# Merged attention: VectorE takes a tile's compressed scores one unit later and gates the compressed output behind the unit's output

### What is the reference?

```python
def compressed_attention(q, kc, vc):
    s = jnp.einsum('bhgtd,bhcd->bhgtc', q, kc).astype(jnp.float32) * scale
    p = jax.nn.softmax(jnp.where(valid, s, NEG_BIG), axis=-1)
    p = jnp.where(valid, p, 0.0)
    o = jnp.einsum('bhgtc,bhcd->bhgtd', p.astype(vc.dtype), vc)
    return o, p
...
    o_cmp, p_cmp = compressed_attention(nq, kc, vc)
    sel_idx = select_blocks(p_cmp)
    o_slc = selected_attention(nq, k_slc, nkv[3], sel_idx, nsa_slopes)
    o_win = window_attention(nq, k_win, nkv[5], nsa_slopes)
    o_nsa = g[0] * o_cmp + g[1] * o_slc + g[2] * o_win
```

### Which lines change?

Step F of every tile moves from offset 0 to offset 1, so from the end of VectorE's list for unit u to that of unit u + 1, where G and F now stand directly behind the output of unit u - 1 and ahead of the biased minima. The other steps keep their places.

```diff
-    OFFSET = {"S": 0, "F": 0, "F2": 1, "E": 2, "N": 3, "I": 4, "I2": 4, "I3": 5, "T": 5, "O": 6, "Z": 7, "G": 7}
+    OFFSET = {"S": 0, "F": 1, "F2": 1, "E": 2, "N": 3, "I": 4, "I2": 4, "I3": 5, "T": 5, "O": 6, "Z": 7, "G": 7}
...
+            def steps(u, *todo):
+                for step, work in todo:
+                    c = at(step, u)
+                    if c is not None and (step not in ("I", "I2", "I3") or c >= 4):
+                        work(c)
+
             for u in issue[0]:
                 bias_min(u)
             for u in range(NU):
                 if u >= 2:
                     output(u - 2)
+                steps(u, ("G", gated), ("F", front))
                 for n in issue[u + 1]:
                     bias_min(n)
-                for step, work in (("G", gated), ("F", front), ("F2", front2), ("N", norm), ("I", importance),
-                                   ("I2", blocks), ("I3", ranking)):
-                    c = at(step, u)
-                    if c is not None and (step not in ("I", "I2", "I3") or c >= 4):
-                        work(c)
+                steps(u, ("F2", front2), ("N", norm), ("I", importance), ("I2", blocks), ("I3", ranking))
             output(NU - 2)
             output(NU - 1)
```

### What does the profiler show before the change?

One profiled execution on the slowest core, in us unless ns is written; L12 is line 12 of the kernel. 1 busy time (PEld: TensorE's weight loads), 2 busy tenths in 40 slices (PEclk: granted clock), 3 DMA queues, 4 the chain that ended last, 5 costly groups with the idle time before them and its releaser, 6 DMA issues. The chain is left out here.

```text
span 2719.6 us, 34490 instructions
## 1 busy us (share of the span) xinstructions
PE 2520.6 (93%) x12812; PEld 2097.8 (77%) x12812; DVE 1396.1 (51%) x3016; ACT 1033.5 (38%) x2381; POOL 199.4 (7%) x205
## 2 busy tenths in 40 slices
PE   8999988999978799989989998896999999999998
PEld 6888777989867688866678887664878888888887
DVE  5244247757788742168827531687563133232235
ACT  4222216656765332168722332444342122131222
POOL 2000001000000112012100001440000000000000
PEclk9999989989999899999999999897999999999999
DMA  4111220000000440100021231003431111111123
GB/s 149 34 46 54 90 64 1 1 1 2 1 1 1 163 138 32 36 10 22 26 72 48 96 124 70 1 1 131 138 111 39 55 50 47 47 50 47 47 65 136
DMA packets 105078, 153.04 MB, mean 56 GB/s; under 512 B 35408, under 2 KB 49872, under 8 KB 104912
## 3 DMA queue, kind: packets, MB, share of 16 engines
q1 hardware_dynamic: 96464, 125.67, 14.9%
q0 software_dynamic: 3840, 12.59, 1.2%
q10 hardware_dynamic: 4608, 12.58, 1.2%
HBM read 121.44 MB, written 29.36 MB: 55 GB/s over the span
## 5 line engine op out<-in xcount | busy, mean ns | idle before, releaser
L202 PE MATMUL banks<-mhT,mmwhi 128*128 128x512 f32 x1024 | 316.0, 390 | 3.8 <-ACT qsq L3147 2.8
L193 PE MATMUL banks<-mmwhi,fT 128*128 128x512 f32 x1024 | 315.7, 390 | 3.7 <-ACT qsq L3147 3.7
L193 PE MATMUL banks<-g1whi,hT 128*128 128x512 f32 (+1 forms) x1024 | 303.8, 380 | 8.3 <-ACT gates L428 2.9
L177 DVE TENSOR_TENSOR mmwlo<-mmwraw,mmwhi 128x512 fp32r<-128x512 f32 x144 | 97.2, 690 | 368.8 <-ACT mmwhi L172 368.8
L172 ACT ACTIVATE mmwhi<-mmwraw 128x512 fp32r<-128x512 f32 x144 | 89.3, 629 | 412.1 <-DMA mmwraw<-in_w_down 207.8
L193 PEld LDWEIGHTS banks<-mmwhi,fT 128*128 128x128 f32 x1024 | 191.8, 188 | 45.2 <-ACT qsq L3147 5.4
L202 PEld LDWEIGHTS banks<-mhT,mmwhi 128*128 128x128 f32 x1024 | 191.6, 188 | 45.3 <-ACT qsq L3147 4.1
L193 PEld LDWEIGHTS banks<-g1whi,hT 128*128 128x128 f32 x1024 | 188.4, 189 | 45.7 <-issue 4.2
L202 PE MATMUL banks<-mhT,mmwlo 128*128 128x512 f32 x512 | 199.3, 389 | 0.0
L193 PE MATMUL banks<-mmwlo,fT 128*128 128x512 f32 x512 | 199.3, 389 | 0.0
L193 PE MATMUL banks<-g1wlo,hT 128*128 128x512 f32 (+1 forms) x512 | 193.9, 379 | 0.0
(11 more groups left out here) (430 smaller groups left out, 5125.6 us busy)
## 6 DMA issues: line engine op xcount, KB each, us to landing
mmwraw<-in_w_up SPq DMA_DIRECT2D x64, 256.0 KB, 2.7
mmwraw<-in_w_down SPq DMA_DIRECT2D x64, 256.0 KB, 2.6
g1wraw<-in_w_in SPq DMA_DIRECT2D x56, 256.0 KB, 2.6
g3wraw<-in_w_in SPq DMA_DIRECT2D x40, 256.0 KB, 2.6
qx<-x_scratch SPq DMA_DIRECT2D x16, 512.0 KB, 6.6
xt<-in_x SPq DMA_DIRECT2D x8, 512.0 KB, 5.2
z_scratch<-zst POOLq DMA_DIRECT2D x16, 256.0 KB, 4.0
cw<-in_cmp_w SPq DMA_DIRECT2D x2, 2048.0 KB, 9.7
```

What stands on the lines that cost most here:

```text
L177: self.nc.vector.tensor_tensor(self.lo[n][:, c], self.raw[n][:, c], f32(self.hi[n][:, c]), ALU.subtract)\
L193: ins = self.nc.tensor.matmul(out, l, r[:, c], start=k == 0 and i == 0, stop=k == self.nk[j] - 1 and i == 2)
L202: ins = self.nc.tensor.matmul(out, l[:, col], r, start=k == 0 and i == 0, stop=k == self.nk[j] - 1 and i == 2)
```

### What were the times without the change?

| | before |
|---|---|
| median of 3 runs, us | 2722.64 (2716.48 to 2725.02) |
| profiled execution, us | 2721.21 |
| its span, us | 2719.6 |
| mean granted TensorE clock | 0.966 |
| TensorE matmul busy, us (share of the span) | 2520.6 (93%) |
| VectorE busy, us (share) | 1396.1 (51%) |
| ScalarE busy, us (share) | 1033.5 (38%) |
| TensorE busy in 440 to 500 us, granted clock | 56.69 of 60, 0.97 |
| TensorE busy in 500 to 560 us, granted clock | 57.19 of 60, 0.89 |
| TensorE busy in 560 to 625 us, granted clock | 60.51 of 65, 0.89 |
| TensorE busy in 625 to 760 us, granted clock | 128.61 of 135, 0.97 |
| granted clock in 510 to 522, 530 to 540 and 540 to 548 us | 1.00 each |

### What happened to the run time?

The kernel now needs 0.79% less time.

| | before | changed |
|---|---|---|
| median of 4 runs, us | 2719.93 (2716.48 to 2725.02) | 2699.96 (2694.35 to 2702.91) |
| ratio to before, 95% interval | | 0.9921 [0.9901, 0.9942] |
| span of the profiled execution, us | 2719.6 | 2698.5 |
| TensorE matmul busy, us | 2520.6 | 2506.4 |
| mean granted clock | 0.966 | 0.97 |

The kernel became 20.0 us faster. TensorE, VectorE, ScalarE and GpSimd run as many instructions in both; VectorE is busy for 1396.1 us before and 1396.2 us after. No work was saved, only idle time and clock.

A forecast was written before the change was run, and what follows sets the result against it. TensorE was taken to set the pace in merged attention, 440 to 740 us. Waits of 7.3 us plus 13.2 us of low clock made at most 20.5 us; 18 us expected back gave 2705 us, range 2698 to 2717.

The forecast's parts named there:

- The stalls: Merged attention, TensorE waiting for the bank of an output behind VectorE's wait for compressed scores: five waits, 7.3 us, return.
- The clock: Matmuls right behind each TensorE wait run at half speed; 13.2 us return, the fifth place taken like the fourth.
- the low clock is paid in full: TensorE stays busy through the slow stretches behind its five waits, so all 13.2 us of lost clock count.
- The sum: Whole change: at most 20.5 us can return, 18 us expected, as some goes to shorter waits TensorE reaches sooner.
- The early tiles: The first three tiles of merged attention have no TensorE wait for the output's bank and gain nothing.
- VectorE's idle time stays: VectorE's wait for compressed scores, 4.16 us in tile 4, keeps its length, with nothing TensorE needs behind it.
- The way to a slower kernel: Work ahead of the biased minimum delays an exponential; three early tiles lose 4.1 us each, five keep theirs: 2735 us; slower 0.04.

### Why was the prediction right, and where it was off?

The main cause of the 20.0 us: one instruction of VectorE, a unit's output, no longer stands behind the wait for the compressed scores, so that TensorE's matmuls no longer stand for its output bank and no longer run at a low clock after it. Moving the compressed scores alone gave 2703.74 us against 2721.33 us before; moving the gating alone gave 2721.92 us, which is nothing; and five idle stretches of TensorE put into the changed kernel by hand brought it back to 2718.65 us. The profiled executions say the same of the stage by itself. From the first compressed scores to the last unit's output it took 295.2 us before, 275.4 us with both moves, 277.2 us with the scores moved alone, 296.5 us with the gating moved alone, and 294.9 us with the idle stretches put in.

- **The stalls.** Predicted: five waits of TensorE for an output bank, 7.3 us in all, go. They went: the five waits are not in the trace after, and the matmuls that had them show 0.3 us of idle time in all, for ScalarE.
- **The clock.** Predicted: 13.2 us of low clock right behind the stalls are given back, with the last stall's share taken like its neighbour's. By the stretches of the trace before it was 13.7 us; in the trace after, the granted clock is 1.00 from 522 to 630 us. The half-speed matmuls are seen directly: 16 of them took 3.67 us behind the first stall, where the granted clock was 0.50 (522.16 to 525.50 us), and 1.90 us without a stall. This is the larger part of the gain, and the ratio of 1.93 is close to that of the two levels, 2.4 and 1.2 GHz; a granted share of 0.58 over 8 us then means that most of the stretch ran at the lower one. The Trainium skill, "TensorE: Matmul & The Clock Gate", Part 1 (The HAM clock gate), states that the engine's clock is at either half or full rate by how busy it has lately been; the 3.67 and 1.90 us agree. "Right behind" was true of the first three stalls only. Behind the fourth the granted clock stayed at 1.00 for 1.8 us and was 0.56 from 597.00 to 600.90 us; behind the fifth it stayed at 1.00 for at least 1.2 us and was 0.57 from 617.00 to 620.50 us.
- **That the low clock is paid in full**, since TensorE stays busy through it. Borne out: the total busy time of TensorE fell by 2520.6 - 2506.4 = 14.2 us with the same 12812 matmuls, close to the 13.7 us of clock. The other 6.9 us of the 21.1 us between the spans are idle time. With the stalls put back by hand the busy time rose again to 2520.2 us.
- **The sum.** Predicted: 18 us of at most 20.5 come back. Measured: 20.0 us between the medians, with an interval of 15.8 to 26.9 us, so the medians alone can't tell 18 from 20. The traces show 19.1 us between the first stall and the end of the stage, so little had to be taken off: TensorE's waits on ScalarE grew by 1.3 us (2.6 to 3.9), and the new ones, of 0.44 and 0.58 us, stand in stretches at 1.00. The predicted time of 2705 us was 5 us too long, 2 us of them by the gain and 2.7 us by the kernel before, whose median moved from 2722.64 to 2719.93 us with one more execution.
- **The early tiles.** Predicted: the first three of the eight tiles have no stall and gain nothing. Some 0.7 us came between the first compressed scores and the first stalled tile; near enough to nothing. Why only the last five stalled can be read from the kernel. In those the compressed values of the tile before (L1380) fall into the same turn as the new compressed scores and take one of the two output banks; the next unit's values then need the bank of the very output that stands behind VectorE's wait. In the trace before, the compressed values at 517.12 us are followed at once by compressed scores, at 517.99 us, and then by the first stall. In the second and third tile a unit's own values lie between the two, and TensorE did not stop.
- **The step that failed: VectorE's idle time stays.** The prediction took VectorE's wait for the compressed scores to keep its length. In 440 to 630 us it fell from 23.5 to 9.5 us, since the output and the gating now run inside what had been the wait; 5.8 us reappear ahead of the outputs (12.2 to 14.4 us) and of the gating (3.6 us of new waits). It changed nothing in the sum, as VectorE doesn't set the pace here, but it was a wrong reading: the wait's length depended on when VectorE got to it.
- **The way to a slower kernel**, a late exponential because work now stands ahead of the biased minima, hardly showed: TensorE waited once, for 0.6 us, on an exponential.

What is left open: whether more output banks, or the compressed values in another turn of TensorE, would do the same without a new order of VectorE was not tried.

### What carries over to other kernels?

On an engine that works its list in order, put the instruction that frees somebody's buffer ahead of any wait for later data, even where that engine is idle half the time: VectorE was busy for 51% of the span here, and one misplaced 0.28 us instruction, in five tiles, cost 20 us. When pricing a stall of TensorE, add the low clock that follows it to the idle time; here it was nearly twice the idle time (13.7 against 7.3 us). When two moves come in one change, time each alone: here one of them, alone, gave nearly the whole gain and the other, alone, nothing.

### What did the runs show of the hardware that was not expected?

The price of one stall varies though its length hardly does. In the kernel before, a stall of 1.41 us was followed by 8 us at 0.58, and one of 1.62 us lay in 10 us at 0.85, with the next 10 us at 0.98; with the stalls put back by hand, five waits of 8.0 us in all lost 11.9 us of clock where the 7.3 us of before lost 13.7 us. What sets the price stays open. It is not the order of the work alone: early in the stage TensorE waits 2.0 us for a copy of ScalarE in every version, and the granted clock of 440 to 460 us, where it lies, was 0.91 before, 0.91 after the change and 0.83 with the stalls put back, though VectorE's order is the same in the last two.

Shorter waits left the clock alone: in the changed kernel TensorE waited 0.44 us within 564 to 572 us and 0.58 us within 590 to 600 us, both at 1.00, and with only the compressed scores moved it waited 1.06 us at 601 us, in a stretch at 1.00.

The Trainium skill, "TensorE: Matmul & The Clock Gate", section "A second HAM failure mode: psum-queue depth-cycling", tells of frequent short idle times between groups of matmuls that cycle through PSUM banks, which make the clock swing between its two levels, so that throughput is lost to the rewarming. The traces here agree on the swing: the five waits of before were for an output bank, 1.2 to 1.6 us each, and the clock fell after all five. The bank itself is not needed for it: the waits put in by hand and the 2.0 us wait for ScalarE were not for an output bank, and the clock fell after them too.
